# Top-k searches in two halves, and a ring of eight homes for the gathered U rows from round 19 on

### What does this kernel compute?

```python
def peer_block(xb, w_q, sub_keys, expert_u, expert_v):      # xb: 128 tokens x 1024
    tb = xb.shape[0]
    q = jnp.einsum('td,de->te', xb, w_q).reshape(tb, PEER_HEADS, 2, D_HALF)      # 8 heads
    s = jnp.einsum('thpc,hpkc->thpk', q, sub_keys).astype(jnp.float32)           # 2 x 128 key scores
    sv, si = lax.top_k(s, PEER_TOPK)                                             # 16 of 128, twice
    cand = sv[:, :, 0, :, None] + sv[:, :, 1, None, :]                           # 16 x 16 sums
    cv, ci = lax.top_k(cand.reshape(tb, PEER_HEADS, PEER_TOPK * PEER_TOPK), PEER_TOPK)
    i1 = jnp.take_along_axis(si[:, :, 0, :], ci // PEER_TOPK, axis=-1)
    i2 = jnp.take_along_axis(si[:, :, 1, :], ci % PEER_TOPK, axis=-1)
    expert = (i1 * N_KEYS + i2).reshape(tb, PEER_HEADS * PEER_TOPK)              # 128 per token
    g = jax.nn.softmax(cv, axis=-1).reshape(tb, PEER_HEADS * PEER_TOPK)
    act = jax.nn.gelu(jnp.einsum('tkd,td->tk', expert_u[expert], xb), approximate=False)
    w = (g * act).astype(xb.dtype)
    return jnp.einsum('tk,tkd->td', w, expert_v[expert])
```

### What was edited?

The search of a head (`retrieve`) becomes two functions: `retrieve_keys`, the two top-16 of 128 keys, and `retrieve_pairs`, the top-16 of the 256 sums and the expert numbers. Three or four products stand between them where there was one block. From gather 608 on (the first of round 19) the U ring has eight homes in place of six; the two added ones are the halves of `yT`, which the last V gathers used already. The first eight V gathers are issued two at a time at four places in place of four at two.

```diff
     URING = 6
+    LONG = 8
+    FREED = 2 * TOPK * (6 * (PASSES - 1) + 1)
...
-        tail_rows = [yT_flat[:, 0:D], yT_flat[:, D:2 * D]] + u_rows
+        u_rows = u_rows + [yT_flat[:, a:a + D] for a in (0, D)]
...
+        def u_home(g):
+            if g < FREED:
+                return g % URING
+            s = (g - FREED) % LONG
+            return (FREED + s) % URING if s < URING else s
+
+        def u_times(g):
+            if g < FREED:
+                return g // URING + 1
+            home = u_home(g)
+            before = (FREED + URING - 1 - home) // URING if home < URING else 0
+            return before + (g - FREED) // LONG + 1
+
+        def u_last(g):
+            if g < FREED + URING:
+                return g - URING
+            return g - LONG if g >= FREED + LONG else -1
...
             def gather_u(g, idx):
-                if g >= WIDE * ROUNDS + URING:
-                    pool.wait_ge(sample_dots, g - WIDE * ROUNDS - URING + 1)
-                elif g >= URING:
-                    pool.wait_ge(dots_done, g - URING + 1)
-                pool.indirect_dma_start(u_rows[g % URING][:, :], None, t["expert_u"][0],
-                                        bass.IndirectOffsetOnAxis(ap=idx, axis=0)).then_inc(u_landed[g % URING], 16)
+                if u_last(g) >= WIDE * ROUNDS:
+                    pool.wait_ge(sample_dots, u_last(g) - WIDE * ROUNDS + 1)
+                elif u_last(g) >= 0:
+                    pool.wait_ge(dots_done, u_last(g) + 1)
+                pool.indirect_dma_start(u_rows[u_home(g)][:, :], None, t["expert_u"][0],
+                                        bass.IndirectOffsetOnAxis(ap=idx, axis=0)).then_inc(u_landed[u_home(g)], 16)
...
-                    if n == 0 and i == 17:
-                        pool.wait_ge(v_idx_ready, 1)
-                        gather_first(0)
-                    if n == 0 and i == 26:
-                        gather_first(4)
+                    if n == 0 and i in (16, 20, 24, 27):
+                        if i == 16:
+                            pool.wait_ge(v_idx_ready, 1)
+                        gather_first(2 * (16, 20, 24, 27).index(i))
...
-                places = (6, 14, 22) if len(heads) == 3 else (10, 19)[:len(heads)]
+                keys_at, pairs_at = ((8, 14, 20), (11, 17, 23)) if len(heads) == 3 else ((9, 17)[:len(heads)], (13, 20)[:len(heads)])
...
-                    if k in places:
-                        search(heads[places.index(k)])
+                    if k in keys_at:
+                        keys_found = retrieve_keys(heads[keys_at.index(k)])
+                    if k in pairs_at:
+                        hd = heads[pairs_at.index(k)]
+                        retrieve_pairs(hd, keys_found)
+                        if hd % 2:
+                            lower(hd // 2)
```

More of the change, by code:

```diff
@@ L1034, in v_place @@
                 return v_rows[j % RING], v_landed[j % RING], LAST // RING + j // (2 * RING) + 1
-            m, before = j % RING, (WIDE * ROUNDS + NS) // URING
-            return tail_rows[m], tail_landed[m], (before if m >= 2 else 0) + j // (2 * RING) + 1
+            last = WIDE * ROUNDS + j % RING
+            home = u_home(last)
+            return u_rows[home], u_landed[home], u_times(last) + j // (2 * RING) + 1
         w_landed = [sem(f"w_landed{i}") for i in range(2)]
@@ L1065, in mix_and_peer @@
         xs_landed = sem("xs_landed")
-        u_landed = [sem(f"u_landed{s}") for s in range(URING)]
+        u_landed = [sem(f"u_landed{s}") for s in range(LONG)]
         v_landed = [sem(f"v_landed{s}") for s in range(RING)]
-        tail_landed = [sem(f"tail_landed{s}") for s in range(2)] + u_landed
         v_used = sem("v_used")
@@ L1266, in gather_first @@
             def gather_first(k):
-                for g in range(k, k + 4):
+                for g in range(k, k + 2):
                     m = tile_at(g)
@@ L1629, in scale_block, with retrieve_keys @@
                 dve.tensor_scalar(h2_in[:, :], h2_in[:, :], r1[:, blk:blk + 1], None, ALU.mult).then_inc(h2_ready, 1)
-            def retrieve(hd):
+            def retrieve_keys(hd):
                 h, n = hd % 2, hd // 2
@@ L1653, in retrieve, with retrieve_pairs @@
                     own.did(dve.max_index(top_i[:, p, 8:16], top_v[:, p, 8:16], s_less[:, p, :]))
+                return own
+            def retrieve_pairs(hd, own):
+                h, n = hd % 2, hd // 2
                 own.did(dve.tensor_tensor(
@@ L1724, in product @@
             def product(g, x, acc, done):
-                rows = u_rows[g % URING]
-                dve.wait_ge(u_landed[g % URING], 16 * (g // URING) + 16)
+                rows = u_rows[u_home(g)]
+                dve.wait_ge(u_landed[u_home(g)], 16 * u_times(g))
                 dve.tensor_tensor_reduce(rows[:, :], rows[:, :], x, 1.0, 0.0, ALU.mult, ALU.add, acc).then_inc(done, 1)
@@ L1752, in search @@
             def search(hd):
-                retrieve(hd)
+                retrieve_pairs(hd, retrieve_keys(hd))
                 if hd % 2:
```

### What did one profiled run look like?

How to read it: one execution, slowest core, us unless ns; L and a number is a source line. 1 busy time by engine, 2 the same in 40 slices (tenths; PEclk the granted TensorE clock), 3 DMA queues, 4 the chain that set the end, 5 groups by cost and what they waited for, 6 DMA issues and landing times.

```text
span 3073.8 us, 28074 instructions
## 1 busy us (share of the span) xinstructions
PE 1805.0 (59%) x9033; PEld 911.8 (30%) x9033; DVE 1953.5 (64%) x5181; ACT 407.4 (13%) x1087; POOL 1973.0 (64%) x2119
## 2 busy tenths in 40 slices
PE   6974666764666667556676654454555555444335
PEld 3743334432333334223333321122222222111001
DVE  1258666656666765666665566677777777777542
ACT  1022010111210101221010111010101111110001
POOL 0036666666666666676666667777677777776775
PEclk9987888876788888678888766766667666675567
DMA  9769999999999999999999999999999999999998
GB/s 335 257 240 379 405 406 405 405 404 413 407 398 406 407 407 402 409 401 406 407 396 406 405 413 404 407 402 413 376 395 396 413 404 404 407 392 390 413 413 347
DMA packets 372130, 1206.14 MB, mean 392 GB/s; under 512 B 38393, under 2 KB 86817, under 8 KB 371986
## 3 DMA queue, kind: packets, MB, share of 16 engines
q0 software_dynamic: 298336, 1083.65, 88.6%
q1 hardware_dynamic: 68610, 117.82, 10.7%
q10 hardware_dynamic: 5040, 2.90, 0.4%
HBM read 1195.46 MB, written 8.76 MB: 392 GB/s over the span
## 4 chain that ended last, share of the span: by engine, by line
DMA 33%; DVE 23%; POOL 19%; issue 10%; PE 9%; ACT 1%; POOLq 0%; ACTq 0%; DVEq 0%
DMA v_all<-in_expert_v_dram,v_idx 13%; DMA wide<-in_expert_u_dram,u_idx 12%; POOL v_all L1263 9%; DMA u_rows<-in_expert_u_dram,u_idx 7%; POOL wide L1251 6%; PE ps_y L2024 5%; DVE wide L1728 4%; POOL u_rows L1251 3%; DVE u_rows L1728 2%; DVE pick L1681 2%; PE ps_a L1966 2%; DVE pick L1687 1%; DVE pick_f L1692 1%; DVE top_i L1646 1%; DVE top_i L1653 1%
## 5 line engine op out<-in xcount | busy, mean ns | idle before, releaser
L2024 PE MATMUL ps_y<-v_all,spread 128*32 128x512 f32 x4032 | 811.6, 947 | 1071.3 <-DMA v_all<-in_expert_v_dram,v_idx 1061.5
L1263 POOL DMA_INDIRECT v_all<-in_expert_v_dram,v_idx x1008 | 955.0, 947 | 447.3 <-issue 275.6
L1728 DVE CUSTOM_DVE_ANT_0 wide<-wide,ps_x 128x1024 f32<-128x1024 f32 x684 | 822.5, 1219 | 578.4 <-DMA wide<-in_expert_u_dram,u_idx 545.2
L1251 POOL DMA_INDIRECT wide<-in_expert_u_dram,u_idx x684 | 646.2, 945 | 306.9 <-issue 173.1
L2024 PEld LDWEIGHTS ps_y<-v_all,spread 128*32 128x32 f32 x4032 | 160.0, 146 | 1503.7 <-issue 1485.9
L1728 DVE CUSTOM_DVE_ANT_0 u_rows<-u_rows,ps_x 128x1024 f32<-128x1024 f32 x340 | 410.7, 1219 | 268.4 <-DMA u_rows<-in_expert_u_dram,u_idx 253.2
L1251 POOL DMA_INDIRECT u_rows<-in_expert_u_dram,u_idx x340 | 321.0, 944 | 148.7 <-issue 84.8
L1966 PE MATMUL ps_a<-wide,h2T 128*128 128x256 f32 x1024 | 267.6, 419 | 10.0 <-ACT h2T L1380 5.4
L1966 PEld LDWEIGHTS ps_a<-wide,h2T 128*128 128x128 f32 x1024 | 210.9, 212 | 113.0 <-issue 71.8
L1836 PE MATMUL ps_m<-hT,w_ring 128*128 128x256 f32 x768 | 193.0, 408 | 0.0
L1836 PEld LDWEIGHTS ps_m<-hT,w_ring 128*128 128x128 f32 x768 | 155.2, 208 | 47.5 <-issue 26.1
(11 more groups left out here) (322 smaller groups left out, 1843.6 us busy)
## 6 DMA issues: line engine op xcount, KB each, us to landing
w_ring<-in_w_in_dram SPq DMA_DIRECT2D x60, 512.0 KB, 10.5
v_all<-in_w_ada_dram SPq DMA_DIRECT2D x24, 1024.0 KB, 7.6
v_all<-in_expert_v_dram,v_idx POOLq DMA_INDIRECT x1008, 8.8
w_ring<-in_w_out_dram SPq DMA_DIRECT2D x24, 512.0 KB, 10.5
wide<-in_expert_u_dram,u_idx POOLq DMA_INDIRECT x684
wide<-in_w_in_dram SPq DMA_DIRECT2D x5, 2048.0 KB, 21.5
out_rows<-in_x_prompt_dram SPq DMA_DIRECT2D x13, 512.0 KB, 7.2
wide<-in_w_q_dram SPq DMA_DIRECT2D x1, 6144.0 KB, 24.2
```

What stands on the lines that cost most here:

```text
L1251: pool.indirect_dma_start(u_rows[g % URING][:, :], None, t["expert_u"][0], bass.IndirectOffsetOnAxis(ap=idx, axis=0)).then_inc(u_landed[g ...
L1263: pool.indirect_dma_start(home[:, :], None, t["expert_v"][0], bass.IndirectOffsetOnAxis(ap=idx, axis=0)).then_inc(landed, 16)
L1728: dve.tensor_tensor_reduce(rows[:, :], rows[:, :], x, 1.0, 0.0, ALU.mult, ALU.add, acc).then_inc(done, 1)
L2024: last = pe.matmul(ps_y[32 * j:32 * j + 32, c * HALF:(c + 1) * HALF], spread[n % 2][:, 32 * m:32 * m + 32], homes[j][0][:, c * HALF:(c + 1 ...
```

### How long did it take before?

| | |
|---|---|
| time, median of 3 runs | 3078.46 us (3077.2 to 3082.27) |
| profiled execution | 3075.6 us, its span 3073.8 us |
| POOL busy | 1973.0 us (64%) |
| DVE busy | 1953.5 us (64%) |
| PE busy | 1805.0 us (59%) |
| bytes moved | 1206.14 MB, mean 392 GB/s over the span |
| gathers (software DMA queue) | 1083.65 MB, 88.6% of 16 DMA engines |
| DVE product, 128x1024 | 1219 ns, x1024 |
| POOL issue of a gather | 945 to 947 ns, x2032 |

### What was predicted before the run?

The prediction took the kernel to be bound by its gathers, with DMA full at share 1.03. From 3078 us it took 14 us for the rounds with three searches and 1 us for the earlier part: 3063 us, range 3047 to 3078.

### What happened to the run time?

About level: a run takes 0.43% less time than it did.

The kernel takes 3065.39 us (median of 5 runs, 3065.02 to 3066.49) against 3078.46 us before (median of 5, 3075.12 to 3082.27): a ratio of 0.9957, interval 0.9944 to 0.9971, 13.1 us less. The forecast was 3063 us.

The account below looks back on a forecast made before the run.

Parts of the forecast that it names:

- The kernel is bound by its gathers, and is full at a DMA share of 1.03: Whole kernel: gathers are the limit; a DMA share of 1.03, seen at 405 and 413 GB/s, was taken as full.
- the 1 us that was given to that part: First two thirds of the kernel: DMA engines already full, so shorter DVE stalls only move POOL's waits; gain about 1 us.
- 14 us of the 17 that the DMA share showed as lost: Rounds with three searches: three 200 us stretches below share 1.03 lose 17 us, of which 14 would be gained.
- 3 of the 17 us: Rounds with three searches: the part of the 17 us loss not counted as gain, since waits for V homes would grow.
- the bound by rate, 27 us: Rounds with three searches: loss reckoned by rate against 413 GB/s, 27 us, given as an upper bound.
- A search holds DVE for some 8 us, and six U homes cover less than that: POOL's 77 us of waits for DVE's products: a search outlasts what six homes cover beyond a gather's own flight.
- both remedies named: U ring and searches: eight homes give two more gathers of slack, and search halves are shorter than the whole.
- Nearly all waits for DVE should go: POOL's waits for DVE's products, 77 us in all, one of them 6.8 us: nearly all were to vanish.
- Some of what it gains will turn into waits for V homes: POOL no longer pauses for U, so part of its gain becomes V-home waits; hence 14 of 17 us.
- the slower case: Later search ends hold back TensorE's quads; 33.5 us of V-home waits grow by half, about 3088 us; slower by over 0.2%: 0.09.

### Why was the prediction right, and where it erred?

**The main cause.** What cost the kernel before its 13 to 16 us was one search in each of the ten rounds with three, placed at product 6 although its scores came later. DVE stood still for 0.7 to 8.5 us and then searched for 8; the six U homes filled, POOL waited 3.0 to 6.8 us, and the DMA engines ran dry. The loss is uneven: of the 13.6 us that rounds 22 to 29 gain when the search is moved, 5.0 are of round 22, where DVE stood still for 8.5 us and the DMA share fell to 0.04 for 4 us, and rounds 20 and 21 gain nothing. Moving that one search from product 6 to 8 and nothing else gave 3062.23 us against 3077.24 (0.9952); moving it to 4 gave 3136.75 us. These two kernels keep six homes and whole searches. The change removes the same stall twice: by its new places and by two more homes. The ring alone gave 3064.65 us, the new search schedule alone 3062.61, both 3065.39.

**The kernel is bound by its gathers, and is full at a DMA share of 1.03: right.** The stretches where the engines were less than full, 390 to 400 GB/s, rose to 401 to 408, and by the start of round 22 the kernel was only about 1 us ahead, the 1 us that was given to that part. The Trainium skill (DMA: Bandwidth & Descriptors, "Where 436 GB/s comes from") puts the ceiling of the SBUF side at 435 GB/s and the share of HBM of one core at about 358, the latter for both cores of a pair streaming ("Measured"). Here one core runs, and the traces hold 405 GB/s over 500 us and 413 over 100 us, nearly all of it reads from HBM (1195 of 1206 MB over the whole span): below the first figure, and not held by the second.

**A part of the change that the prediction did not weigh.** In round 0 the first V gathers go out two at a time in place of four. With whole searches at products 9 and 17 and bursts of four, round 1 started 14.6 us later than before, which the time (3073.64 us) shows only in part; with the same searches and the gathers in twos it started 1.6 us later, and with searches in halves and bursts of four 1.3 us later. It takes the bursts and the whole searches at those places together to lose that time, and the change has neither.

**The size, 14 us of the 17 that the DMA share showed as lost: close.** The trace gained 11.8 us in rounds 22 to 29, and the medians differ by 13.1. That 3 of the 17 us would go to V homes was a guess, and no run tests it. Reading the loss from the share was the better of the two ways; the bound by rate, 27 us, was reached by no kernel, the best (the new search schedule with six homes) taking 3062.61 us against 3079.07.

**"A search holds DVE for some 8 us, and six U homes cover less than that": this step failed, though the forecast time held.** With the first search at product 8, whole searches of 8 us and six homes, the kernel took 3062.23 us; POOL waited up to 2.2 us for a U home, so six homes do fall a little short of 8 us, but in round 24 the share stayed between 1.00 and 1.03, and the whole gain was there. Before, the hold was 8 us plus the wait for scores, 25.8 us in eight searches from 2100 to 2800 us. That wait was in the trace, on DVE's side, and I had asked only what POOL waited for. Hence both remedies named (more homes, shorter halves) were put down to the wrong deficit, and the one that needs no memory and no division was missed. The forecast time held because two more homes cover the longer hold too: with eight homes and the search still at product 6, DVE waited 32.3 us for scores and POOL at most 1.6 us for a U home. With eight homes, halves or whole searches made no difference: 3065.39 and 3066.92 us.

**"Nearly all waits for DVE should go": right for those that matter.** From 1700 to 2950 us the total only halved, from 76.8 to 37.9 us, but none over 0.7 us was left, against 6.8 before.

**"Some of what it gains will turn into waits for V homes": right in direction, and harmless.** They rose from 33.5 to 86.3 us, while the DMA share in the rounds with three searches rose from 0.99 to 1.01 before to 1.01 to 1.02. This also takes the ground from the slower case, where growth by half (17 us) was to cost 10 us, a figure that no sum led to: they grew by more than that, and cost little or nothing. Of the waits for U homes only long ones had a price: by the DMA share 5.6 us for the one of 6.77 us in round 22, 1.6 us for the one of 4.57 us in round 24, and none for the one of 4.40 us in round 21.

**Left open.** Both parts together gain 2 to 3 us less than the new schedule with six homes or the one moved search alone; the runs do not overlap, but the intervals of the ratios do (0.9944 to 0.9971 against 0.9933 to 0.996 and 0.9938 to 0.9965). With eight homes the longest wait for a V home from 1885 to 2900 us is 7.8 us, with six and the new schedule 3.5; whether that is the reason was not tried. Nor was it tried why a wait of 4.4 us cost nothing in one round and one of 4.6 us did cost something in another, and 10 of the 59.5 us that the search at product 4 cost are more than POOL's waits grew by.

### What carries over to other kernels?

Where an issuing engine feeds a queue that is nearly full, count only the stretches in which the queue runs dry: here 86.3 us of waits for V homes went with a queue all but full (shares of 1.01 to 1.02), and ten waits for U homes, 44.6 us together, cost the 13 to 16 us. When a ring runs full, ask first why its consumer was away so long, and look at the consumer's own waits before adding homes; one search placed two products too early cost as much as two more homes gained. And put a fixed place in a schedule behind the arrival of its data, with a test in both directions: here two products too early cost 15.0 us and four cost 74.5, while whole searches later than product 8 were not tried in these rounds.

### What was not expected of the hardware?

The queue of issued gathers hid a wait of its issuer of 1.64 us (the share stayed between 1.00 and 1.03) and once one of 4.40 us (1.03 all through); of one of 4.57 us it hid the greater part (1.6 us lost), of one of 6.77 us little (5.6 us lost). POOL issues a gather every 1.24 us (0.94 busy and 0.30 between two), which at 524,288 bytes is 422 GB/s, only 2% above the 413 that the engines moved from 2800 to 2900 us; by this estimate a drained queue is refilled slowly, and after the wait in round 22 the share was still 0.89 and 0.94 in the next two stretches of 4 us. With the search at product 4 in place of 6, the ten waits grew by 49.5 us and the time by 59.5: at that length nothing more of a wait was hidden.
